# A diffusion backbone layer on one core: deeper weight prefetch and later gate steps in the first stage, row scaling ahead of the transposes in the norms, narrower last down products

**Profiler page.** How to read it: one execution, slowest core, us unless ns; L and a number is a source line. 1 busy time by engine, 2 the same in 40 slices (tenths; PEclk the granted TensorE clock), 3 DMA queues, 4 the chain that set the end, 5 groups by cost and what they waited for, 6 DMA issues and landing times. The chain is left out here.

```text
span 3078.1 us, 44051 instructions
## 1 busy us (share of the span) xinstructions
PE 2981.5 (97%) x18185; PEld 2467.9 (80%) x18185; DVE 1809.2 (59%) x2022; ACT 961.0 (31%) x1214; POOL 19.5 (1%) x27
## 2 busy tenths in 40 slices
PE   6899999999999999999979999999998999999998
PEld 3588888888888888888868899777777888888887
DVE  3337555675665656565664566666646655655666
ACT  3222221222222122221352356222245333443433
POOL 0000000000000000000000000000000000000000
PEclk9999999999999999999989999999999999999999
DMA  9725454454544557575713354000254555555553
GB/s 354 279 96 194 141 171 151 151 178 132 197 146 155 205 205 263 187 271 203 284 54 108 96 167 142 9 9 9 84 191 151 192 191 181 179 191 185 191 191 123
DMA packets 307187, 508.15 MB, mean 165 GB/s; under 512 B 8252, under 2 KB 230020, under 8 KB 291172
## 3 DMA queue, kind: packets, MB, share of 16 engines
q1 hardware_dynamic: 304800, 496.83, 47.9%
q0 software_dynamic: 1408, 8.86, 0.7%
q10 hardware_dynamic: 836, 0.33, 0.0%
HBM read 503.85 MB, written 2.15 MB: 164 GB/s over the span
## 5 line engine op out<-in xcount | busy, mean ns | idle before, releaser
L2171 PE MATMUL ps<-xn,parts 128*128 128x512 f32 (+1 forms) x8992 | 1791.6, 361 | 5.8 <-DVE parts L1448 3.2
L2171 PEld LDWEIGHTS ps<-xn,parts 128*128 128x128 f32 x8992 | 1518.5, 189 | 276.3 <-issue 6.7
L1448 DVE TENSOR_TENSOR parts<-raw,parts 128x1024 fp32r<-128x1024 f32 x632 | 755.4, 1220 | 414.2 <-ACT parts L816 413.9
L816 ACT ACTIVATE parts<-raw 128x1024 fp32r<-128x1024 f32 x634 | 656.3, 1055 | 1095.7 <-PE ps L2171 862.4
L2171 PE MATMUL ps<-parts,h_parts 128*128 128x512 f32 x3168 | 729.8, 390 | 1.6 <-DVE h_f L1493 1.5
L2171 PEld LDWEIGHTS ps<-parts,h_parts 128*128 128x128 f32 x3168 | 591.5, 188 | 135.4 <-issue 6.1
L1481 DVE SCALAR_TENSOR_TENSOR macc<-raw,cs,macc 128x2048 f32<-128x2048 f32 x150 | 348.0, 2345 | 0.0
L1575 DVE TENSOR_TENSOR acc<-acc,ps 128x512 f32<-128x512 f32 x160 | 110.0, 687 | 212.5 <-PE ps L2171 212.5
L854 ACT ACTIVATE h_parts<-h_f 128x512 fp32r<-128x512 f32 (+1 forms) x42 | 35.1, 836 | 355.7 <-DVE h_f L1540 355.7
L1540 DVE TENSOR_TENSOR h_f<-silu_g,ps 128x1024 f32<-128x1024 f32 x20 | 24.4, 1221 | 145.8 <-PE ps L2171 145.8
L2171 PE MATMUL ps<-parts,xn 128*128 128x512 f32 x384 | 91.6, 394 | 0.0
(11 more groups left out here) (239 smaller groups left out, 1242.3 us busy)
## 6 DMA issues: line engine op xcount, KB each, us to landing
raw<-in_w_mod SPq DMA_DIRECT2D x144, 1024.0 KB, 5.6
raw<-in_w_up SPq DMA_DIRECT2D x88, 1024.0 KB, 5.2
raw<-in_w_down SPq DMA_DIRECT2D x88, 1024.0 KB, 5.2
raw<-in_w_gate SPq DMA_DIRECT2D x84, 1024.0 KB, 5.1
raw<-in_w_in SPq DMA_DIRECT2D x41, 1024.0 KB, 5.3
raw<-in_w_out SPq DMA_DIRECT2D x16, 1024.0 KB, 5.1
gate_raw<-in_w_gate SPq DMA_DIRECT2D x4, 1024.0 KB, 9.0
gr<-gain_rows POOLq DMA_DIRECT2D x3, 1024.0 KB, 5.6
```

Of the source, the lines that this page charges most:

```text
L816: nc.scalar.activation(parts[:, unit % PART_SLOTS, 0, :], raw[:, slot, b * UNIT:(b + 1) * UNIT], ACT.Copy).then_inc(hi_ready, 1)
L1448: nc.vector.tensor_tensor(parts[:, pslot, 1, :], raw[:, slot, b * UNIT:(b + 1) * UNIT], parts[:, pslot, 0, :].bitcast(F32), ALU.subtract)\
L2171: return nc.tensor.matmul(o, lhsT, rhs, start=start, stop=stop)
```

**Starting point.**

- time, median of 3 runs: 3076.25 us (3075.31 to 3080.96)
- the profiled execution's own time: 3079.89 us
- its span in the profile: 3078.1 us
- TensorE busy: 2981.5 us (97%)
- VectorE busy: 1809.2 us (59%)
- ScalarE busy: 961.0 us (31%)
- DMA queue of the weights: 496.83 MB, 47.9% of 16 engines
- mean granted TensorE clock: 0.991

**Task.**

```python
def rmsnorm(x, g):
    xf = x.astype(jnp.float32)
    y = xf * lax.rsqrt(jnp.mean(xf * xf, axis=-1, keepdims=True) + RMS_EPS)
    return (y * g.astype(jnp.float32)).astype(x.dtype)
def pre(x, mod, i, g):
    return rmsnorm(x, g) * (1.0 + mod[3 * i + 1]) + mod[3 * i]
def post(x, y, mod, i, g, res_w):
    return x + res_w * mod[3 * i + 2] * rmsnorm(y, g)
def swiglu(h, w_gate, w_up, w_down):
    return (jax.nn.silu(h @ w_gate) * (h @ w_up)) @ w_down
...
def reference(x, c, ctx, c_ctx, w_mod, b_mod, g_pre, g_post, w1_gate, w1_up, w1_down,
              w_in, conv_w, a_log, dt_bias, g_onorm, w_out, w2_gate, w2_up, w2_down):
    b = x.shape[0]
    for l in range(DEPTH):
        mod_l = (jax.nn.silu(c) @ w_mod[l] + b_mod[l]).reshape(b, N_MOD, D_MODEL).transpose(1, 0, 2)[:, :, None, :]
        mod_c = (jax.nn.silu(c_ctx) @ w_mod[l] + b_mod[l]).reshape(N_MOD, 1, 1, D_MODEL)
        x = post(x, swiglu(pre(x, mod_l, 0, g_pre[l, 0]), w1_gate[l], w1_up[l], w1_down[l]), mod_l, 0, g_post[l, 0], 0.5)
        ctx = post(ctx, swiglu(pre(ctx, mod_c, 0, g_pre[l, 0]), w1_gate[l], w1_up[l], w1_down[l]), mod_c, 0, g_post[l, 0], 0.5)
        qc, kc, vc, bc, gc, zc, fc = mixer_inputs(pre(ctx, mod_c, 1, g_pre[l, 1]), w_in[l], conv_w[l], a_log[l], dt_bias[l], dwconv)
        ql, kl, vl, bl, gl, zl, fl = mixer_inputs(pre(x, mod_l, 1, g_pre[l, 1]), w_in[l], conv_w[l], a_log[l], dt_bias[l], conv_rows)
        o_c, o_l = gdn_bidir(qc, kc, vc, bc, gc, ql, kl, vl, bl, gl)
        x = post(x, mixer_output(o_l, zl, fl, g_onorm[l], w_out[l]), mod_l, 1, g_post[l, 1], 1.0)
        x = post(x, swiglu(pre(x, mod_l, 2, g_pre[l, 2]), w2_gate[l], w2_up[l], w2_down[l]), mod_l, 2, g_post[l, 2], 0.5)
        if l + 1 < DEPTH:
            ctx = post(ctx, mixer_output(o_c, zc, fc, g_onorm[l], w_out[l]), mod_c, 1, g_post[l, 1], 1.0)
            ctx = post(ctx, swiglu(pre(ctx, mod_c, 2, g_pre[l, 2]), w2_gate[l], w2_up[l], w2_down[l]), mod_c, 2, g_post[l, 2], 0.5)
    return x
```

**Patch.** First stage: from the second quarter on, the four chunks of the scale row go to buffers of their own (`extra`, in the place of the input rows, free once these are transposed), and the ring carries the others. Of the four gate steps of a quarter one stands behind the fourth product of the next quarter, and three behind its eighth. Norms: the rows are multiplied by 1/rms into another buffer by VectorE and ScalarE in halves of 1024 columns, and TensorE turns them with plain transposes; `rdiag` is gone. Last round: the down product of columns 1024 to 2047 is done in two blocks of 512 columns one after the other, and the first of them is added and scaled ahead of the second. Three semaphores of the DeltaNet gates are merged into others.

```diff
--- before.py
+++ after.py
@@ -46,7 +46,7 @@
 K_G, K_BETA, K_BG, K_GAMMA, K_KD, K_LASTF, K_LASTB, N_SC = 0, 1, 2, 3, 4, 5, 6, 7
 
-PAT_START = "mmmmmmmm" * 4
+PAT_START = "m" * 20
 PAT_FIRST = "w" * 8
 PAT_BOTH = ("wm" * 8 + "w" * 4) * 2
 PAT_LAT = "wmm" * 8 + "w" * 4
@@ -177,6 +177,7 @@
         x_again = sb("x_again", [P, 4, D], R_XN)
         acc = sb("acc", [P, 4, D], R_ACC)
         y2 = sb("y2", [P, 2, D], R_ACC)
+        extra = sb("extra", [P, 4, 2 * UNIT], R_ACC)
         h_parts = sb("h_parts", [P, 2, GT, TOK], R_H, F32R)
         h2_parts = sb("h2_parts", [P, 2, GT, SEQ], R_H, F32R)
         xt = sb("xt", [P, KT, TOK], R_XN + 4 * KT * TOK)
@@ -201,7 +202,6 @@
         mod_row_st = qz("mod_row_st", [P, 2, 512])
         vec_rows = qz("vec_rows", [KT, N_VEC, P])
         macc = sb("macc", [P, 2, D], R_QZ)
-        rdiag = sb("rdiag", [P, 4, P], R_QZ)
         junk = sb("junk", [P, D], R_PARTS)
         cb = Bump(R_C, R_END)
         c1 = cb("c1", [P, 2 * P])
@@ -318,6 +318,17 @@
             return [acc[:, 0, :], acc[:, 1, :], x1[:, 0, :], x1[:, 1, :]] if r == 0 else [y2[:, 0, :], y2[:, 1, :]]
+        def scaled_of(r):
+
+            return [acc[:, t, :] for t in range(4)] if r == 0 else [x1[:, t, :] for t in range(2)]
+
+        DV_TILES, AC_TILES = (((0, 1, 2), (0, 1)), ((0,), (0,))), (((3,), (2, 3)), ((1,), (1,)))
+        DV_DONE, AC_DONE = ((3, 5), (6, 7)), ((1, 3), (4, 5))
+
+        def ring_at(q, r, e):
+
+            return 4 * r + e if q == 0 else 4 + 4 * q + e
+
         OUT_ORDER = [(0, 2), (0, 3), (1, 2), (1, 3), (0, 0), (0, 1), (1, 0), (1, 1)] + [(2 + n // 4, n % 4) for n in range(8)]
         OUT_LAST = {11: 0, 15: 1, 23: 2, 31: 3}
         OUT_AHEAD = 10
@@ -391,6 +402,7 @@
         raw_landed = [sem(f"raw_landed{n}") for n in range(RAW_SLOTS)]
         raw_free = [sem(f"raw_free{n}") for n in range(RAW_SLOTS)]
+        extra_free = sem("extra_free")
         gate_landed, gate_free = (sem("gate_landed0"), sem("gate_landed1")), sem("gate_free")
         hi_ready = sem("hi_ready")
         even_ready = sem("even_ready")
@@ -403,7 +415,7 @@
         ssq_ok, ms_ok, root_ok, rb_ok, x_scaled, xT_ok = (
             sem("ssq_ok"), sem("ms_ok"), sem("root_ok"), sem("rb_ok"), sem("x_scaled"), sem("xT_ok"))
         v_ok, v_dv, v_hi, xn_ok = sem("v_ok"), sem("v_dv"), sem("v_hi"), sem("xn_ok")
-        sq_ok, x_ok, rdiag_ok = sem("sq_ok"), sem("x_ok"), sem("rdiag_ok")
+        sq_ok, x_ok, xs_dv, xs_ac = sem("sq_ok"), sem("x_ok"), sem("xs_dv"), sem("xs_ac")
         row_out, gr_ok = sem("row_out"), sem("gr_ok")
         gam_out = sem("gam_out")
         gam_in = (sem("gam_in0"), sem("gam_in1"))
@@ -444,8 +456,8 @@
         nfull_ok, nlo_ok, ones_ok = sem("nfull_ok"), sem("nlo_ok"), sem("ones_ok")
         nsq_ok, nss_mm, nln_ok, nr_ok, norm_ok = sem("nsq_ok"), sem("nss_mm"), sem("nln_ok"), sem("nr_ok"), sem("norm_ok")
         out_ok = sem("out_ok")
-        ab_sem = {k: sem(k) for k in ("ab_hi", "ab_x", "ab_abs", "ab_e", "ab_ln", "ab_w", "ab_r0", "ab_rw", "ab_r", "ab_sp", "ab_m",
-                                      "ab_me", "ab_g", "ab_b", "ab_ea", "abT", "abT_ok", "gcum", "gexp", "ab_bg")}
+        ab_sem = {k: sem(k) for k in ("ab_hi", "ab_x", "ab_abs", "ab_e", "ab_ln", "ab_w", "ab_r0", "ab_r", "ab_sp", "ab_m",
+                                      "ab_me", "ab_g", "ab_ea", "abT", "abT_ok", "gcum", "gexp", "ab_bg")}
         class Head:
@@ -496,7 +508,7 @@
                         for kh in range(2):
                             src.append(chunk_src(w, D, 8 * kh, 8, g * GROUP + 256 * half, 256))
                 for nb in range(4):
-                    if seg.mods:
+                    if seg.mods or (seg is S_F2L and nb >= 2):
                         src.append(chunk_src(down, DFF, g * GT, GT, 512 * nb, 512))
                     else:
                         src.append(chunk_src(down, DFF, g * GT + 2 * (nb % 2), 2, 1024 * (nb // 2), 1024))
@@ -518,8 +530,16 @@
             for q in range(4):
                 for r in range(2):
                     for e in range(4):
-                        load(S_ST, 0, S_ST.mods[8 * q + 4 * r + e],
-                             chunk_src(w_mod, D, 4 * e, 4, r * D + 512 * q, 512))
+                        src = chunk_src(w_mod, D, 4 * e, 4, r * D + 512 * q, 512)
+                        if q and r:
+                            if q == 1:
+                                sp.wait_ge(xT_ok, KT)
+                            else:
+                                sp.wait_ge(extra_free, 4 * (q - 2) + e + 1)
+                            sp.dma_start(extra[:, e, :].rearrange("p (k n) -> p k n", k=4), src)\
+                                .then_inc(x_landed[e], 16)
+                        else:
+                            load(S_ST, 0, ring_at(q, r, e), src)
                     if r == 0:
                         if q >= 2:
                             sp.wait_ge(gate_free, q - 1)
@@ -882,8 +902,11 @@
             def first_copy(q, r):
-                p = S_ST.pos + S_ST.mods[8 * q + 4 * r + 3]
-                act.wait_ge(raw_free[p % RAW_SLOTS], p // RAW_SLOTS + 2)
+                p = ring_at(q, r, 3)
+                if q and r:
+                    act.wait_ge(extra_free, 4 * q)
+                else:
+                    act.wait_ge(raw_free[p % RAW_SLOTS], p // RAW_SLOTS + 2)
                 if q:
                     act.wait_ge(mod_T, 2 * (q - 1) + r + 1)
                 nc.scalar.activation(mod_row_st[:, r, :], ps[:, 6 + r, :], ACT.Copy).then_inc(mod_copied, 1)
@@ -980,7 +1003,14 @@
                     nc.scalar.activation(sq_wide[:, h, :], rows_of(r)[t][:, 1024 * h:1024 * h + 1024], ACT.Square,
                                          accum_out=st_x[:, t, h:h + 1]).then_inc(sq_ok, 1)
                 inv_root(3 + 2 * r, num, sum_x, ln_x, r_x)
-                next_units(1)
+                act.wait_ge(rb_ok, 3 + 2 * r)
+                for h in range(2):
+                    for t in AC_TILES[r][h]:
+                        cols = slice(1024 * h, 1024 * h + 1024)
+                        nc.scalar.activation(scaled_of(r)[t][:, cols], rows_of(r)[t][:, cols], ACT.Copy,
+                                             scale=r_x[:, t:t + 1]).then_inc(xs_ac, 1)
+                    if h == 0:
+                        next_units(1)
                 def hi(n):
                     act.wait_ge(v_dv if n % 2 else v_ok, (VD_AT if n % 2 else V_AT)[r] + 2 * (n // 2) + 2)
@@ -1109,10 +1139,9 @@
                 nc.vector.scalar_tensor_tensor(ab_e, ab_w, -1.0, ab_e, ALU.add, ALU.subtract).then_inc(A["ab_r0"], 1)
             if part == 2:
                 dve.wait_ge(A["ab_ln"], 1)
-                nc.vector.reciprocal(ab_w, ab_w).then_inc(A["ab_rw"], 1)
+                nc.vector.reciprocal(ab_w, ab_w).then_inc(A["ab_r0"], 1)
             if part == 3:
-                dve.wait_ge(A["ab_r0"], 1)
-                dve.wait_ge(A["ab_rw"], 1)
+                dve.wait_ge(A["ab_r0"], 2)
                 nc.vector.tensor_tensor(ab_e, ab_e, ab_w, ALU.mult).then_inc(A["ab_r"], 1)
                 dve.wait_ge(A["ab_r"], 1)
                 nc.vector.tensor_tensor(ab_e, ab_ln, ab_e, ALU.subtract).then_inc(A["ab_r"], 1)
@@ -1124,7 +1153,7 @@
                 dve.wait_ge(A["ab_ea"], 1)
                 nc.vector.tensor_scalar(ab_x, ab_x, ealog[:, 0:1], -1.0, ALU.mult, ALU.mult).then_inc(A["ab_g"], 1)
                 dve.wait_ge(A["ab_me"], 1)
-                nc.vector.tensor_tensor(ab_e, ab_ln, ab_w, ALU.mult).then_inc(A["ab_b"], 1)
+                nc.vector.tensor_tensor(ab_e, ab_ln, ab_w, ALU.mult).then_inc(A["ab_g"], 1)
             if part == 5:
                 dve.wait_ge(A["abT"], 1)
                 dve.wait_ge(row_out, 32)
@@ -1555,6 +1584,14 @@
                     if u >= 16 and u % 2:
                         j, tiles = (u - 17) // 2, N // P
                         cols = slice(512 * j, 512 * j + 512)
+                        if last and j >= 2:
+                            dve.wait_ge(units_done, ubase + u + 1)
+                            bank = WIDE_BANKS[j - 2]
+                            nc.vector.tensor_tensor(a[:, :, cols], a[:, :, cols], ps[:, bank:bank + 2, :],
+                                                    ALU.add).then_inc(down_added, 1)
+                            if j == 2:
+                                scale_rows(rows, N, a, 2)
+                            continue
                         if tiles == 2:
                             if j % 2:
                                 for e in range(2):
@@ -1707,10 +1744,13 @@
                 next_units(0)
                 total(st_x[:, 0:num, :], sum_x[:, 0:num], SQ_X[r] + 2 * num)
                 dve.wait_ge(rb_ok, 3 + 2 * r)
-                nc.vector.tensor_tensor(rdiag[:, 0:num, :], ident.unsqueeze(1).to_broadcast([P, num, P]),
-                                        r_x[:, 0:num].unsqueeze(2).to_broadcast([P, num, P]), ALU.mult)\
-                    .then_inc(rdiag_ok, 1)
```

(61 more changed lines are left out.)

**Effect.** The kernel needs nearly the same time, 0.14% less.

The changed kernel took 3073.57 us (median of 20 runs, 3071.76 to 3075.75), the kernel before 3077.78 us in as many (3074.02 to 3082.0). The ratio is 0.9986, 95% interval 0.998 to 0.9992: a gain of 4.3 us, between 2.5 and 6.2. It is faster, as forecast, but by half of what was forecast, and outside the range. Of the 6.1 us between 3073.57 and the forecast 3067.5 us, 1.5 us is the starting point: the forecast was taken off 3076.25 us, the median of three runs, and that of twenty is 3077.78.

What follows compares the result with a forecast made beforehand. TensorE, busy for 97% of the span, was taken as the bound, so its gaps and spared work count. Gains of 1 + 4.5 + 3.6 + 0.1 = 9.2 us gave 3067 us; predicted 3067.5 us, between 3062 and 3073.

Steps and rivals of the forecast that it cites:

- the latent norm: Latent norm: turning falls from 8.7 to 4.3 us, first unit starts at about 2322.2 us instead of 2325.8; gain 3.6 us.
- the first stage: First stage: unhindered DMA brings the last modulation chunk near 114 us, fold at 125.2 instead of 127.0; 1.8 us, counted 1.
- the transpose in the norms: Both norms: a transpose takes one matmul instruction a block, turning by the scaled identity two; the larger part of the gain.
- First norm: First norm: first unit at about 1577.6 us instead of 1579.5, six items turned later save 3 us; 4.5 us counted.
- The transfer part of the step: First stage: an unhindered DMA queue has the last modulation chunk, after 42.7 MB, near 114 us.
- Tail: Tail: the last chain stays, and what moves earlier ran beside it; gain 0.1 us.
- The rival: Norm transposes at half clock lose the norms' gain, the 9.1 us gate block runs so too: 3083.5 us; slower given 0.05.

**Why the prediction was right on the direction and wrong on the size.**

The forecast was 3067.5 us, 8.7 us below the 3076.25 then known, in a range from 3062 to 3073. The measured gain is 4.3 us (ratio 0.9986, 0.998 to 0.9992), and 3073.57 us lies just above the range. Two terms of the sum failed: the latent norm was put at 3.6 us and gave 1.6, as the wait of VectorE for ScalarE was left out, and the first stage was put at 1 us and gave nothing, as the gate steps stood behind the last transfer.

**The main cause of the gain is the transpose in the norms**, and that step was right. A block of 128x128 fp32 took two TensorE instructions as a product with the scaled identity and takes one as a transpose. With the norms alone the kernel gained 6.8 us (4.0 to 9.5) by the ratio, 4.5 us by the medians. With the same scaled rows, but plain products with the identity, it took 9.8 us more than that (3083.07 against 3073.28 us), 4.6 us more than before. So scaling the rows ahead, which also starts the turning later, costs about 4.6 us and halving the instructions gives it back twice over. One trace before and one after give 4.2 us for the first norm and 1.6 for the latent one; the other traces bound how far that can be trusted. Three with the old norms have 39.2, 39.0 and 40.0 us for the first and 20.5, 21.4 and 20.9 for the latent one. Four with the new norms have 35.0 us for the first each time, and three of them 18.9, 19.1 and 19.3 for the latent one (the fourth had TensorE kept busy ahead of it). So the latent norm gave 1.2 to 2.5 us, never the 3.6 of the forecast.

**First norm, 4.5 us forecast: right.** From the known 1/rms to the first eviction of the projection the trace shows 39.2 us before and 35.0 after, 4.2 us. The two parts of the forecast fit too: the first products of the normed input start 10.2 us behind 1/rms instead of 11.7 (1.5 us, forecast 1.9), and the turning done later saves the other 2.7 us (forecast 3).

**Latent norm, 3.6 us forecast: mis-sized, it gave 1.6.** The span from 1/rms to the first reduction of the feed-forward went from 20.5 to 18.9 us. The forecast had the first unit, the first products of the normed input, start at 2322.2 us instead of 2325.8, because VectorE scales a half row in about 0.65 us. That is 5.6 us behind 1/rms instead of 9.1. The first unit came 7.5 us behind (2319.70 against 2312.19), with VectorE's first eviction of a turned block 4.0 us behind (2316.15). The half rows took 0.75 us each, the weight split between them 1.23, and ahead of the split VectorE waited 1.37 us for ScalarE, which had a half row of 1.15 us to scale before it could write the hi part of the weights. The forecast gives no term for this wait. Before the change VectorE's first eviction also came 4.0 us behind 1/rms (2320.65 against 2316.62), so nothing was gained up to there. That the wait makes up the miss is read from the timeline; no run took it away. This is the timeline of VectorE after the change:

```profile
2312.22 0.75 DVE L1750 TENSOR_SCALAR x<-y,r_x 128x1024 f32<-128x1024 f32 x1 [0.60 <-ACT r_x L991]
...
2314.35 1.23 DVE L1477 TENSOR_TENSOR parts<-raw,parts 128x1024 fp32r<-128x1024 f32 x1 [1.37 <-ACT parts L836]
2315.49 0.75 DVE L1750 TENSOR_SCALAR x<-y,r_x 128x1024 f32<-128x1024 f32 x1
2316.15 0.99 DVE L1765 TENSOR_SCALAR wk<-ps,pre_a,modT 128x256 f32<-128x256 f32 x2
```

The clock is at most a fifth of the miss of 2.0 us, though the transposes ran at half clock for most of their 6.4 us: with TensorE kept busy ahead of them they took 3.9 us at full clock, the first unit started only 0.4 us earlier relative to 1/rms, and the reduction 0.2 us earlier.

**First stage, 1 us forecast: it gave nothing.** Here the weights of the shift and scale rows come by DMA, a fold ends each row, and the gate steps (12 matmuls each, of the first feed-forward round) fill TensorE beside it. With this part alone the ratio is 1.0003 (0.9994 to 1.0012), so it gave nothing that can be measured. The transfer part of the step was right: the queue ran at 387 GB/s from 20 to 100 us, and the last chunk's product began at 114.8 us (forecast: 114). The place of the gate steps then took it all back. TensorE waited for DMA before each of the last two products, 1.5 and 1.7 us after the change, with three gate steps ready that stood behind them; they then took 8.5 to 10.5 us between the last product and the fold. With the steps between the products the fold began at 121 us, and the whole change took 3070.05 us instead of 3073.57, ratio 0.9972 (0.9961 to 0.9984), with every execution below every one of the changed kernel. With the new buffers alone and the steps where they were, the kernel was 4.0 us faster than with the steps moved. The forecast saw the 9.1 us behind the last product, and its end of the fold (125.2 us) was met in one trace (124.95, in the shortest execution of that kernel); what it set it against was a single trace of before.

**That reference was one execution.** Its fold ended at 127.0 us. In two other traces with the same first stage, of kernels in which only the norms were changed, it ended at 123.7 and 126.4. In the slowest of the three two gate steps behind waits for a chunk took 4.59 us instead of 3.02, at a mean granted clock of 0.66 from 60 to 65 us and 0.78 from 85 to 90; from 60 to 80 us DMA moved 329 GB/s, where the fastest had 358. That the ring slots came free later is the likely link; no run separates it from the rest. A gain of 1.8 us read off such a stage is within what the stage varies.

**Tail, 0.1 us forecast: right.** From the last add to the residual the traces show 4.0 us both times: the add and scaling that moved earlier had run beside the chain.

**The rival** was that the gate block would run at half clock and the transposes too, for 3083.5 us. Both happened in part in the trace of the changed kernel (36 matmuls in 10.49 us, at 0.50 from 115 to 120 us and 0.90 behind it; transposes at 0.50 up to about 2319 us), but they cost 2.0 us against the 8.50 of another trace, and 0.2 to 0.4 us in the latent norm, and not the 9.1 us and the whole gain of the norms.

In the first norm half clock cost nothing. After the change its transposes ran at it for some 5.4 us; in the trace with the gate steps between the products the transposes ran at it for some 2.8 us, TensorE then waited 2.05 us for VectorE instead of 0.75, and the span to the first eviction was 35.0 us in both. With the old products by the scaled identity the same span moved between 39.0 and 40.0 us.

What stays open: whether the latent norm would gain its missing 1.4 us if ScalarE wrote the weights' hi part ahead of its half row. The narrower down products were never run alone; the traces show nothing for them (741.0 us from the latent norm's reduction to the end both before and after).

**What to carry to other kernels.**

Where an engine waits for transfers and has other work ready, that work belongs in the gaps, not behind the last transfer: deeper prefetch gave 2 to 3 us with the gate steps between the products and nothing with them behind, and the place alone was worth 3.5 to 4 us. An fp32 block that only has to be turned costs half as many TensorE instructions as a transpose, which paid here even though two other engines must scale the rows first; but count the waits of these engines for each other, as the forecast left out one of 1.4 us. Don't price a stage that waits for DMA from one trace: this one's end moved by 3 us with unchanged code, and even the norms moved by 1 us.

**What the runs showed of the hardware.**

The granted clock rises during transposes alone. In the first norm with the norms changed alone, TensorE was idle for 17.1 us and then did nothing but transposes from 1566.26 to 1573.59 us, and these are its windows (behind the length: busy time of PE, PEld, DVE, ACT and POOL, then granted clock, DMA share and GB/s):

```profile
1568.00:1570.00 2.00, 2.00 (x11) 2.00 (x11) 1.81 (x5) 1.97 (x5) 0.00 (x0) 0.50 0.52 136
1570.00:1572.00 2.00, 2.00 (x11) 2.00 (x10) 2.00 (x5) 2.00 (x5) 0.00 (x0) 0.51 1.07 379
1572.00:1574.00 2.00, 1.59 (x15) 1.35 (x13) 2.00 (x5) 2.00 (x5) 0.00 (x0) 1.00 0.03 9
```

The clock is at 1.2 GHz up to 1572 us and at 2.4 GHz then, and the next product starts at 1574.21. The Trainium skill, page "TensorE: Matmul & The Clock Gate", section "Part 4: PE-mode transpose", says that the full clock does not engage for transposes, since they don't count as busy in the same way. For these fp32 transposes the trace disagrees, and the measurement decides.

The same code can meet either clock. The 36 matmuls of the three gate steps behind the last product took 8.50, 9.34 and 10.49 us in three traces with the same first stage; in the first the product ahead of them ran at full clock (1.06 us), in the others at half (1.94 us), after waits for DMA of 1.65, 0.77 and 1.69 us.
